# A two-layer decoder trunk: one conditioning vector summed later on another engine, and the expert stream v begun 25 tiles behind u

**Profiler page.** The page is one execution under the profiler, slowest core; times in us unless marked ns, Lnnn a source line. Parts: engine busy times, 40 slices in busy tenths (PEclk is TensorE's granted clock), DMA queues, the critical chain, the costliest instruction groups (busy, mean ns, idle before and its releaser), DMA issues.

```text
span 1738.5 us, 13449 instructions
## 1 busy us (share of the span) xinstructions
PE 1494.9 (86%) x3868; PEld 651.0 (37%) x3868; DVE 1060.0 (61%) x2514; ACT 382.3 (22%) x945; POOL 1099.7 (63%) x1132
## 2 busy tenths in 40 slices
PE   3999779879999969999898779998989977777777
PEld 2745434433333324444343224444434422222222
DVE  6657975686566845345436787436345887644444
ACT  2221212221111123132311223133122212111111
POOL 4222667776566766656646777646665777777773
PEclk8999899989999999999999999999999999999999
DMA  9999779999999999999999999999999999999997
GB/s 370 401 398 363 279 281 396 373 409 409 409 410 409 409 409 409 409 409 409 410 409 409 409 409 395 410 409 409 408 409 406 374 392 391 407 409 410 409 410 308
DMA packets 198558, 685.14 MB, mean 394 GB/s; under 512 B 23603, under 2 KB 24277, under 8 KB 198486
## 3 DMA queue, kind: packets, MB, share of 16 engines
q0 software_dynamic: 158976, 578.88, 84.4%
q1 hardware_dynamic: 38450, 104.01, 15.4%
q10 hardware_dynamic: 1060, 1.39, 0.2%
HBM read 683.16 MB, written 1.05 MB: 394 GB/s over the span
## 4 chain that ended last, share of the span: by engine, by line
DMA 42%; PE 28%; POOL 19%; issue 7%; DVE 3%; SPq 1%; ACT 1%; POOLq 0%; DVEq 0%; ACTq 0%
DMA net_u<-in_peer_u,net_cols 27%; PE pair L1110 11%; DMA net_v<-in_peer_v,net_cols 10%; POOL net_v L679 9%; POOL net_u L679 9%; PE pair L246 7%; PE pair L178 6%; DMA net_w<-in_a_w_in 3%; DVE net_u L1968 2%; PE pair L255 1%; DMA net_v<-in_a_w_out 1%; DMA net_v<-in_ada_w 1%; SPq L167 1%; PE pair L714 0%; PE pair L842 0%
## 5 line engine op out<-in xcount | busy, mean ns | idle before, releaser
L1110 PE MATMUL pair<-net_v,net_diags 128*128 128x512 f32 x1984 | 961.9, 617 | 166.5 <-DMA net_v<-in_peer_v,net_cols 159.6
L679 POOL DMA_INDIRECT net_u<-in_peer_u,net_cols x512 | 520.8, 1017 | 271.9 <-DVE net_u L1968 130.8
L679 POOL DMA_INDIRECT net_v<-in_peer_v,net_cols x512 | 514.9, 1006 | 231.8 <-issue 118.2
L1968 DVE SCALAR_TENSOR_TENSOR net_u<-net_u,pair 128x1024 f32<-128x1024 f32 x320 | 390.2, 1220 | 390.0 <-DMA net_u<-in_peer_u,net_cols 389.5
L1110 PEld LDWEIGHTS pair<-net_v,net_diags 128*128 128x128 f32 x1984 | 358.7, 193 | 715.3 <-DMA net_v<-in_peer_v,net_cols 365.9
L1484 ACT ACTIVATE net_diags<-ident,net_cols 128x128 f32<-128x128 f32 x496 | 164.9, 391 | 822.6 <-DVE net_cols L1631 822.6
L1968 DVE SCALAR_TENSOR_TENSOR net_u<-net_u,net_x_tok 128x1024 f32<-128x1024 f32 x192 | 234.0, 1222 | 142.0 <-DMA net_u<-in_peer_u,net_cols 142.0
L246 PE MATMUL pair<-net_w,net_work 128*128 128x512 f32 x432 | 199.0, 596 | 0.0
L246 PEld LDWEIGHTS pair<-net_w,net_work 128*128 128x128 f32 x432 | 81.8, 191 | 100.3 <-issue 99.7
L178 PE MATMUL pair<-net_w,net_work 128*128 128x512 f32 x176 | 84.7, 632 | 6.3 <-ACT net_work L1145 3.0
L280 POOL DMA_DIRECT2D net_u<-in_ada_w x42 | 22.6, 541 | 67.5 <-DVE net_cols L294 32.8
(11 more groups left out here) (280 smaller groups left out, 1017.5 us busy)
## 6 DMA issues: line engine op xcount, KB each, us to landing
net_u<-in_ada_w POOLq DMA_DIRECT2D x42, 512.0 KB, 9.9
net_w<-in_ada_w SPq DMA_DIRECT2D x32, 512.0 KB, 7.2
net_w<-in_b_w_qo SPq DMA_DIRECT2D x32, 512.0 KB, 6.9
net_w<-in_peer_wq SPq DMA_DIRECT2D x32, 512.0 KB, 7.6
net_w<-in_kv_w SPq DMA_DIRECT2D x26, 512.0 KB, 7.1
net_v<-in_ada_w POOLq DMA_DIRECT2D x20, 512.0 KB, 12.1
net_w<-in_peer_wq SPq DMA_DIRECT2D x4, 2048.0 KB, 19.0
net_u<-in_peer_u,net_cols POOLq DMA_INDIRECT x512, 18.1
```

Source lines behind the costliest of these rows:

```text
L679: eng.indirect_dma_start(slot, None, rows, bass.IndirectOffsetOnAxis(ap=idx[:, i, k:k + 1], axis=0)).then_inc(landed, 16)
L1110: mm = eng.matmul(acc[q % 2][:, at], diag[n % DIAGS][:, :], vb[n % V_SLOTS][:, at], start=(k == 0), stop=(k == SEL - 1))
L1968: eng.scalar_tensor_tensor(out=u, in0=u, scalar=1.0, in1=tokens[:, :], op0=ALU.mult, op1=ALU.mult, accum_out=dot[:, n:n + 1]).then_inc(dot ...
```

**Timings so far.**

| | before |
|---|---|
| median of 3 runs (lowest, highest) | 1738.51 us (1735.53 to 1740.36) |
| the profiled execution: its own time, its span | 1740.29 us, 1738.5 us |
| busy share: TensorE, VectorE, GpSimd, ScalarE | 86%, 61%, 63%, 22% |
| DMA: bytes, mean rate over the span | 685.14 MB, 394 GB/s |
| DMA rate in most of the 40 slices of 43.5 us | 409 GB/s |
| DMA rate in slices 5 and 6 (174 to 261 us) | 279 and 281 GB/s |
| the chain that ended last | DMA 42%, TensorE 28%, GpSimd 19% |
| VectorE: last conditioning addition ends; head 0's list; head 1's list | 173.6, 182.0, 191.9 us |
| VectorE: one conditioning addition | 1.28 us |
| VectorE: first dot product begins | 193.6 us |
| TensorE: scores of the first route end | 161.5 us |

**Reference program.**

```python
cs = silu(c)
for l in range(2):
    mod = cs @ ada_w[l] + ada_b[l]
    sh1, sc1, g1, sh2, sc2, g2 = jnp.split(mod, 6, axis=-1)
    xn = _ada_rmsnorm(x, mix_norm[l], sh1, sc1)
    y = _mlstm(xn, ...) if l == 0 else _fox(xn, ..., k_sh, v_sh, f_cum)
    x = x + g1 * y
    xn = _ada_rmsnorm(x, ffn_norm[l], sh2, sc2)
    y = _peer(xn, peer_wq[l], peer_subkeys[l], peer_u[l], peer_v[l])
    x = x + g2 * y
    if l == 0:
        k_sh, v_sh, f_cum = _shared_kv(x, cs, kv_ada_w, kv_ada_b, ...)   # sh, sc = split(cs @ kv_ada_w + kv_ada_b)

def _peer(xn, wq, subkeys, u, v):          # for each 128 tokens
    q = (xc @ wq).reshape(T, 8, 2, 128)
    s_top, i_top = top_k(einsum('thpd,pkd->thpk', q, subkeys), 16)
    ...                                    # 16 best pairs of each head -> idx, gate = softmax(best)
    act = gelu(einsum('thkd,td->thk', u[idx], xc))
    return einsum('thk,thkd->td', gate * act, v[idx])
```

**Change tried.** The scale of the shared keys and values (the second half of `kv_ada_w`) is no longer the tenth matrix of `AdaSum`. It becomes a fifth vector (VEC4) of SyncE's stream, summed on TensorE during the gathers; the vectors now come every 13 tiles instead of every 16. `AdaSum` has 72 tiles instead of 80. In `route_first` both heads are done in one go, and `mlstm_scale(1)` comes after them; `mlstm_y(1)` moves behind dot product 3. `FIRST_LAG` goes from 17 to 25, so that v's third tile is gathered with u tile 26 instead of 18, and the second group's residual addition, its mean, its root and its evacuation move from tiles 12, 13, 22 and 16 to tiles 20, 21, 28 and 24.

```diff
--- before.py
+++ after.py
@@ -346,7 +346,7 @@
 
     U_SLOTS = 8
     V_SLOTS = 10
-    LAG, FIRST_LAG = 12, 17
+    LAG, FIRST_LAG = 12, 25
 
     def lag(m):
         return (10 if m < G else max(LAG, FIRST_LAG - m // 2)) - max(0, m - (N - 48)) // 8
@@ -413,11 +413,12 @@
                   "wq1": (a["peer_wq"][0], WCOLS, GROUP, 3), "out0b": (wo, 0, GROUP, 1)}
         for n in range(2, 4):
             blocks[f"wq{n}"] = (a["peer_wq"][0], n * WCOLS, GROUP, 4 - n % 2)
-        VECTORS = 4
+        VECTORS = 5
         CHAIN = {"K": (wk, 0), "Q": (wq, 0), "V": (wk, 1), "O": (wq, 1), "OUT": (a["b_w_out"][0], 0),
                  "WQa": (a["peer_wq"][1], 0), "WQb": (a["peer_wq"][1], 1)}
         source = {f"VEC{i}": a["ada_w"][1].rearrange("(p c) n -> p c n", p=P)[:, :, (G1 + i) * D:(G1 + i + 1) * D]
-                  for i in range(VECTORS)}
+                  for i in range(VECTORS - 1)}
+        source["VEC4"] = a["kv_ada_w"].rearrange("(p c) n -> p c n", p=P)[:, :, D:2 * D]
         for g in range(G):
             for name, (mat, n) in CHAIN.items():
                 source[f"{name}/{g}"] = mat.rearrange("(c p) n -> p c n", p=P)[:, :, n * D:(n + 1) * D]
@@ -438,15 +439,14 @@
         ada_slots = [src[:, n * D:(n + 1) * D] for src in (u_all, v_all) for n in range(8)] + so + [x_tok[:, :]]
         SO1_SLOT, TOK_SLOT = 17, 18
         ada_late = [(6, 7, 4, 5, SO1_SLOT, TOK_SLOT)[n % 6] for n in range(48, 72)]
-        ada_late += [(6, 7, 4, 5, SO1_SLOT)[n % 5] for n in range(8)]
-        TOK_FIRST, TOK_LAST = 48 + ada_late.index(TOK_SLOT), 71 - ada_late[23::-1].index(TOK_SLOT)
+        TOK_FIRST, TOK_LAST = 48 + ada_late.index(TOK_SLOT), 71 - ada_late[::-1].index(TOK_SLOT)
         ada = AdaSum(ph, chip, [(a["ada_w"][0], 0, sc0[:, 0:D]), (a["ada_w"][0], D, sc0[:, D:2 * D]),
                                 (a["ada_w"][0], 2 * D, cols[:, 0:D]), (a["ada_w"][0], 3 * D, cols[:, D:2 * D]),
                                 (a["ada_w"][0], 4 * D, sc0[:, 0:D]), (a["ada_w"][0], 5 * D, sc0[:, D:2 * D]),
                                 (a["ada_w"][1], D, row_ffn[:, :]), (a["ada_w"][1], 0, B[:, :]),
-                                (a["kv_ada_w"], 0, flat[:, 0:D]), (a["kv_ada_w"], D, flat[:, D:2 * D])],
+                                (a["kv_ada_w"], 0, flat[:, 0:D])],
                      ada_slots, u_in + v_in[2:] + v_in[0:2] + [ph.sem("tok_loaded")], [n if n < 16 else (4, 5, 6, 7, 16, 17)[(n - 16) % 6] for n in range(48)] + ada_late, {2: gate_in})
-        ADA = 80
+        ADA = 72
 
         def u_landed(n):
 
@@ -552,8 +552,8 @@
         RANK = {(0, g, j): r for r, (g, j) in enumerate(FIRST)}
         RANK.update({(1, g, j): 8 + 4 * g + j for g in range(G) for j in range(4)})
         QUERY_AT = {2: 6, 3: 9, 4: 12, 5: 16, 6: 21, 7: 26}
-        ROW_AT, VEC_AT, VEC_EVERY = 46, 52, 16
-        VEC_END = VEC_AT + VEC_EVERY * (VECTORS - 1) + 14
+        ROW_AT, VEC_AT, VEC_EVERY = 46, 52, 13
+        VEC_END = VEC_AT + VEC_EVERY * (VECTORS - 1) + 12
         def slower(tiles):
             return tiles * 7 // 5
 
@@ -606,7 +606,7 @@
             eng.wait_ge(pj.done, max(pj.last["wq2"], pj.last["wq3"]))
             for name in source:
                 if name == "K/0":
-                    eng.wait_ge(ada_ps, 9)
+                    eng.wait_ge(ada_ps, 8)
                     eng.wait_ge(idx_done, 2 * PAIRS)
                 st.load(eng, name, source[name])
             eng.wait_ge(x_ffn, 3)
@@ -654,12 +654,12 @@
             mlstm_root(0)
             ada.load(eng, 55, 11)
             norm_root(2)
-            ada.load(eng, 66, 14)
+            ada.load(eng, 66, ADA - 66)
 
             def roots():
-                yield 2 - POOL_SHIFT
+                yield 8 - POOL_SHIFT
                 mlstm_root(1)
-                yield 22 - POOL_SHIFT
+                yield 28 - POOL_SHIFT
                 norm_root(3)
                 for g in range(G):
                     s = START[g]
@@ -916,14 +916,12 @@
                 column_sums(row_ffn, 0, DC, bank[6][:, DC * VECTORS:DC * VECTORS + DC])
                 yield ROW_AT + 3
                 column_sums(flat, 0, DC, bank[6][:, DC * VECTORS + DC:DC * VECTORS + 2 * DC])
-                yield ROW_AT + 4
-                column_sums(flat, DC, DC, bank[6][:, DC * VECTORS + 2 * DC:DC * VECTORS + 3 * DC])
                 eng.wait_ge(rows.done, 1)
                 for u in range(VECTORS):
-                    for k, at in enumerate((0, 4, 8, 11)):
+                    for k, at in enumerate((0, 3, 6, 9)):
                         yield VEC_AT + VEC_EVERY * u + at
                         st.vector(eng, f"VEC{u}", bank[4:6], chip.cs, 2 * k, 2 * k + 2)
-                    yield VEC_AT + VEC_EVERY * u + 14
+                    yield VEC_AT + VEC_EVERY * u + 12
                     eng.wait_ge(row_done, u + 1)
                     for j in range(DC):
                         mm = eng.matmul(bank[6][:, DC * u + j:DC * u + j + 1], row[0:1, j * P:(j + 1) * P],
@@ -1295,11 +1293,11 @@
                 eng.activation(acc[(q + 1) % 2][:, :], x_tok[:, :], ACT.Copy).then_inc(tok_near, 1)
 
             def first_queries():
-                yield 7 - ACT_SHIFT
+                yield 8 - ACT_SHIFT
                 eng.wait_ge(x_mix, 2)
                 square(3, 1)
                 scale(3, 1)
-                yield 9 - ACT_SHIFT
+                yield 10 - ACT_SHIFT
                 eng.wait_ge(x_turned, 4)
                 evacuate(F, pair[1], coef_ffn[0], mod_col(0, SH2), DC // 2, DC // 2).then_inc(xn_done, 1)
                 yield QUERY_AT[2] + 1
@@ -1320,10 +1318,10 @@
 
             def vectors():
                 yield ROW_AT + 6
-                eng.wait_ge(ada_ps, 9)
+                eng.wait_ge(ada_ps, 8)
                 rows.act(eng, 0, row_ffn, pair[2])
                 for u in range(VECTORS):
-                    yield VEC_AT + VEC_EVERY * u + 12
+                    yield VEC_AT + VEC_EVERY * u + 10
                     eng.wait_ge(st.taken, st.through(f"VEC{u}"))
                     if u:
                         eng.wait_ge(vec_ps, u)
@@ -1610,11 +1608,10 @@
                         op0=ALU.mult, op1=ALU.add)))
                     eng.tensor_scalar(idx[:, 0, cut], key[:, 0, cut], 0.0, None, ALU.add
                                       ).then_inc((idx_first, idx_done)[h], 1)
-                    if h == 0:
-                        eng.wait_ge(ada_ps, 5)
-                        eng.wait_ge(num_sq, 2)
-                        add_mod(mod_col(1, SH1), AUX[:, 4 * DC:5 * DC], DC)
-                        mlstm_scale(1)
+                eng.wait_ge(ada_ps, 5)
+                eng.wait_ge(num_sq, 2)
+                add_mod(mod_col(1, SH1), AUX[:, 4 * DC:5 * DC], DC)
+                mlstm_scale(1)
 
             def normalise(i):
                 eng.wait_ge(exp_done, i + 1)
@@ -1636,7 +1633,7 @@
             READY.update({i: QUERY_AT[RANK[0, i // PAIRS, i % PAIRS]] + 10 for i in range(2, 2 * PAIRS)})
 
             def routes():
-                yield 9 - DVE_SHIFT
+                yield 11 - DVE_SHIFT
                 for n, _ in enumerate(route(1)):
                     if n % 2:
                         yield
@@ -1764,33 +1761,34 @@
             masked(2, pw[2], bank[0])
             weighed(1, 2, bank[1])
             weighed(2, 3, bank[6])
-            ada.add(eng, 54, 6)
+            ada.add(eng, 54, 8)
             eng.wait_ge(pj.done, pj.through("out1", 0))
             eng.wait_ge(row_copied, 1)
             add_mix(0, pair[1])
-            ada.add(eng, 60, 1)
+            ada.add(eng, 62, 1)
             mean(2)
             eng.wait_ge(ada_ps, 4)
             eng.wait_ge(dve_step, add_mod(mod_col(0, SH2), AUX[:, 2 * DC:4 * DC], 2 * DC))
             coefficients(coef_ffn[0], mod_col(0, SC2), FFN_NORM).then_inc(mod_ready, 1)
-            ada.add(eng, 61, 3)
+            ada.add(eng, 63, 2)
             eng.wait_ge(mod_ready, 2)
             eng.wait_ge(x_turned, 3)
             evacuate(C, pair[2], coef_ffn[0], mod_col(0, SH2), 0, DC // 2).then_inc(xn_done, 1)
-            ada.add(eng, 64, 16)
+            ada.add(eng, 65, ADA - 65)
             route_first()
-            mlstm_y(1, pair[0])
 
             def vectors():
-                yield 12 - DVE_SHIFT
+                yield 3 - DVE_SHIFT
+                mlstm_y(1, pair[0])
+                yield 20 - DVE_SHIFT
                 eng.wait_ge(pj.done, pj.through("out1", 1))
                 add_mix(1, pair[1])
-                yield 13 - DVE_SHIFT
+                yield 21 - DVE_SHIFT
                 mean(3)
-                yield 16 - DVE_SHIFT
+                yield 24 - DVE_SHIFT
                 eng.wait_ge(x_turned, 4)
                 evacuate(F, pair[1], coef_ffn[0], mod_col(0, SH2), 0, DC // 2).then_inc(xn_done, 1)
-                yield 17 - DVE_SHIFT
+                yield 25 - DVE_SHIFT
                 eng.wait_ge(ada_ps, 6)
                 at = mod_col(0, G2)
```

(7 more changed lines are left out.)

**Estimate beforehand.** The prediction took DMA to bound the kernel, so only its idle time could change. Its terms, +4, -7 to -8 and -1 to -4, summed to about -7 us, giving 1731.5 us, range 1721 to 1742 us.

**After the run.** Run time went up by 0.54%.

| | before | after |
|---|---|---|
| median (lowest, highest), 27 runs each | 1738.68 us (1729.96 to 1744.62) | 1747.93 us (1739.70 to 1750.93) |
| ratio after / before | | 1.0054, 95% interval 1.0041 to 1.0067 |
| span of the profiled execution | 1738.5 us | 1744.0 us |
| DMA: bytes, mean rate | 685.14 MB, 394 GB/s | 685.14 MB, 393 GB/s |
| share of the DMA engines' time for the queue of GpSimd, of SyncE | 84.4%, 15.4% | 83.6%, 16.0% |

The account below looks back on a forecast made before the run.

Parts of the forecast that it names:

- What bounds the kernel: Whole kernel: DMA bounds it, 685 MB at 409 GB/s being 1675 us; only the some 63 us of idle DMA can change.
- The opening: Up to 195 us: first gather about 10 us sooner, no gain by itself; DMA perhaps 4 us behind at 195 us.
- the hole before the third v gather: At 220 to 230 us: eight more u tiles fill nearly all of 6.7 us idle DMA, counted as -7 to -8 us.
- the three stretches of 10 us before: Kernel before, 170 to 190 and 220 to 230 us: DMA loses 5.6, 5.2 and 6.7 us.
- The loss at 320 to 360 us: DMA loses about 4 us there; VectorE, about eight dot products ahead, should give back 1 to 4 us.
- The bytes cost those 10 us later: The 4.2 MB leaving the opening empty DMA 10 us sooner and cost those 10 us later, in the full stream.
- The way to the slower side: VectorE reaches the third route before its scores; stalls of 8 to 12 us give about 1745 us; chance of slower 0.14.
- The fifth vector's TensorE work: The fifth vector adds some 7 us of TensorE work where DMA is the limit, which costs nothing.

**Why the prediction was wrong.**

The forecast was 1731.5 us; 1747.9 us were measured, 0.54% slower instead of 0.4% faster.

**Main cause.** DMA bounds the kernel, so what counts is the time in which DMA runs dry: the length of a stretch times the share by which its rate is below 409 GB/s. The change lets it run dry for 8 us from 310 to 320 us (75 GB/s), at a wait that was there before and that works as a gate for the gathers. VectorE needs the gelu of batch 4 (expert tiles 32 to 35), and ScalarE gives it only after two copies for which TensorE must have finished its queries, 27 us after the gelu of batch 3. In front of this gate DMA now has 14 us less to move: 4.2 MB of conditioning went behind it (10.2 us at 409 GB/s), and GpSimd gets 79 gathers out before it instead of 82 (3.8 us), because with v further behind, a slot of v comes free only after the gate. The gate opens only 7.2 us sooner (311.3 against 318.5 us). That makes 6.8 us more of dry time; 6.9 us were measured up to 340 us, in one profiled execution of each kernel. The same sum gives the dry time of four further variants within 0.3 us.

With the gelu of batches 4 to 12 given one batch sooner and nothing else altered, the changed kernel took 1740.0 us, a ratio of 1.0006 (0.9986 to 1.0027) to the kernel before instead of 1.0054. The same edit on the kernel before gave 0.9987 (0.9965 to 1.0009). So it gave back 0.48% in one and 0.13% in the other, and by these ratios some two thirds of the loss hang on this gate; whether the last 0.19% is a loss can't be told at these intervals.

**What bounds the kernel: right.** DMA bounds it and only dry time counts; in eight kernels span minus dry time stays within 2.2 us, once the bytes that one of them lacks are counted. The Trainium skill ("DMA: Bandwidth & Descriptors", section "Where 436 GB/s comes from") says that the HBM side, at some 358 GB/s for each of two cores that share it, binds such transfers. This case's trace doesn't agree for one core that runs alone: the full slices show 409 GB/s, and the measurement decides.

**The opening, forecast as +4 us by 195 us, and -7 to -8 us for the hole before the third v gather: right in kind, and their sum was too good.** The first gather came 10.9 us sooner, as forecast (171.96 against 182.88 us). Read by its rate, DMA was dry for 8.6 us more from 150 to 180 us, 3.0 us less before that, 5.5 us less from 180 to 230 us, and 0.9 us less from there to 300 us. The wait of 7.4 us for "out1" did vanish. Together that is -0.8 us and not -3 to -4 us. (The forecast's 5.6, 5.2 and 6.7 us for the three stretches of 10 us before were read from DMA's busy share; by the rate they are 5.9, 6.4 and 7.7 us.) The sum's last gain was partly taken by new short waits: VectorE, doing the second route among its dot products, held up four gathers from 213 to 223 us, for 6.7 us in all.

**The loss at 320 to 360 us, of which 1 to 4 us were to come back through VectorE's lead: the step that failed.** In that stretch itself DMA was dry for 1.9 us less (389 instead of 370 GB/s), but just ahead of it, from 300 to 320 us, where the kernel before lost nothing, 9.5 us were lost. From 300 to 340 us that makes 11.4 us instead of 3.9: 7.5 us were added. The prediction read that loss as VectorE being short of time, from its busy 38.3 of 40 us, and so took eight dot products' lead for a gain. The busy VectorE was working off the backlog of a stop. In the kernel before it had waited 13.7 us for the gelu just ahead of that stretch (its busy time from 310 to 320 us is 1.3 us). In the changed kernel that wait was 16.7 us: its lead ended in a longer wait for another engine.

**"The bytes cost those 10 us later", taken as even with 10 us saved in the opening: the wrong bookkeeping.** In front of a gate bytes are free until they fill the time up to it; behind it, in this kernel, DMA is full and each costs its time. With the key-value scale left out of the kernel altogether, 4.2 MB or 10.2 us less at 409 GB/s, the time stayed (ratio 1.0001, 0.9982 to 1.0021). So moving the 4.2 MB from the opening to behind the gate costs up to 10 us unless the gate moves with them. With only this half of the change the kernel was 0.33% slower (0.12 to 0.53%), and the gate moved by 1.6 us. With only the other half, v begun 25 tiles behind u, it was 0.33% slower too (0.16 to 0.49%).

**The way to the slower side was named, at 1745 us, but too cheaply and with the wrong waiter.** It had VectorE waiting for a route's scores, and that wait was 1.3 us. What it met first was the gelu. Given a chance of 0.14, it was the outcome; that its figure came within 3 us of the measured time is luck, since the wait that it was worked out for hardly came.

**The fifth vector's TensorE work, forecast as 7 us that cost nothing: the size was wrong, and no cost shows.** Its products took 14.4 us (71.9 against 57.5 us for all vectors). From 400 to 1000 us, where they lie, both kernels show 409 GB/s.

What set the time of the gate is in part shown. TensorE was busy without a pause for the 68 us up to it in the changed kernel and for the 55 us up to it in the kernel before, with queries and sums of v tiles. In the changed kernel this work began when a v tile landed, at 242.1 us, and took 68.7 us. With only v begun later, and nothing taken out of the opening, it began at 252.6 us, again when a v tile landed, and took 69.2 us, so that its gate was 3.8 us later than in the kernel before: the first gathers had come 11.6 us later than in the changed kernel. What stays open is which part of TensorE's work would best be moved behind the gate: no run changed its order. A smaller lag did not help: at 21 instead of 25 the kernel was still 0.36% slower (0.20 to 0.52%), with a stop of 17.2 us. It was not tried to fill the time in front of the gate with the stream's first loads; their slots hold query weights then.

**What to carry to other kernels.**

When DMA bounds a kernel, look for the gates that all transfers stand behind, and book bytes on the side of the gate on which they lie: in front of it they may be free, and behind it, where DMA is full, they cost their time. Count the transfers that can be given before the gate, too: an order that holds back one slot until after it took three away here. A busy share of 95% just behind a long wait can be a backlog and not a bottleneck; read the wait ahead of it before giving that engine a lead. An activation that another engine needs early shouldn't stand in program order behind copies that wait for a third one; moving it up took out the hole here without taking away any work.

**What the runs showed of the hardware.**

DMA went on at full rate for some microseconds after the gathers had stopped, for as long as transfers were pending. In the kernel after, GpSimd gave none from 279.6 to 287.3 us, and DMA moved 400 GB/s from 260 to 280 us and 404 GB/s from 280 to 290 us. The last u gather given before this stop landed 16.3 us after its issue, and from 279 to 290 us SyncE's queue, with query weights, moved 1.20 of 4.44 MB. Before the next stop, from 304.4 us, the last gather landed 7.2 us after its issue and SyncE's queue moved nothing. The first stop, of 7.7 us, was hidden, and the second, of 9.8 us, left 8.2 us of DMA dry from 310 to 320 us. The views of DMA from 278 to 282 us and from 304 to 308 us:

```profile
net_u<-in_peer_u,net_cols POOLq DMA_INDIRECT x1, 16.3
```

```profile
net_u<-in_peer_u,net_cols POOLq DMA_INDIRECT x1, 7.2
```

So stops of GpSimd of nearly equal length cost nothing or nearly all of themselves, by what was pending at their start.
